# The final norm formed inside the expert blocks of a hybrid pooling, gMLP and mixture-of-experts layer

## The chip, the core and the metric

One core of a Trainium2 chip runs the whole kernel. Its engines are TensorE (PE in the profile, its weight loads PEld), VectorE (DVE), ScalarE (ACT), GpSimd (POOL) and SyncE (SP). Each takes its instructions in order from its own queue; they meet through semaphores, and transfers run on 16 DMA engines. The metric is device time in microseconds.

## What is computed

Inputs are 2048 rows of a prompt and 32 rows of a sample, 1024 wide, in float32. A layer of two mixers makes `h`, the residual stream, and `hn`, its norm; that part is hardly touched here. Then each row goes to the two best experts of its best group, and one last norm follows:

```python
    hn = rmsnorm(h, g_ffn).reshape(B * L, D)
    y = h + hier_moe(hn, w_group, b_group, w_router, b_router, w_gate, w_up, w_down).reshape(B, L, D)
# an expert, on rows xb_i of hn:  silu(xb_i @ w_gate[e]) * (xb_i @ w_up[e]), then @ w_down[e],
# weighted by the row's gate and added at the row's place
def rmsnorm(x, g):
    y = xf * lax.rsqrt(jnp.mean(xf * xf, axis=-1, keepdims=True) + EPS) * g.astype(jnp.float32)
# outputs: y_prompt = rmsnorm(hp, g_final), y_sample = rmsnorm(hs, g_final), and some state rows
```

There are 16 experts with 1024 x 512 gate and up matrices and a 512 x 1024 down matrix. A row's output is final only once both of its experts have been added.

## The kernel before

**Stages.** Phase one (TensorE's first 1200 us) makes h and hn, stores both to device memory (`h_dram`, `hn_dram`), and scatters each routed row's number and weight into a table of slots in memory (`slot_dram`, two fields). Phase three is the expert loop. Phase four, a block of its own, reads h back in tiles of 128 rows, norms it and stores the outputs.

**The expert loop.** The helper `experts` loops over 16 experts and, inside, over that expert's blocks of 128 rows; `peel` splits off the first block of an expert, in which the expert's weights are also split into a high and a low float32r part (`split`, `down`). Every engine runs this loop on its own, with semaphores between them. Every product is made of three matmuls (high x high, high x low, low x high: L1595 to L1597). Block j on TensorE: gate matmuls; up matmuls, in two halves, with the transposes of the first half of the hidden rows among them; `gu_done`; then `rows_of_x` (L1583), the transposes of the next block's rows, which wait for the gather into `x_rows`; then the down matmuls into `bankY`, which wait until the last block's `bankY` has been read. ScalarE evicts the high parts, the sigmoid and, in `weigh` (L1450), `bankY` times the routing weight into `y_rows`. VectorE makes the low parts and the two hidden products (L1563, and L1568 behind `gu_done`).

**GpSimd's part.** `fetch_and_add` (L1398) runs once per block. It waits until the transposes of block j are through, copies the indices of the next block, gathers its rows of hn (L1409), waits for the last scatter and for y, and scatters y with an addition in memory onto `h_dram` (L1417). `wait_apart` is a wait followed by a plain semaphore increment. SyncE loads the next expert's weights as the low parts release their places (L1365, L1368, L1371).

**The end.** The block of phase three closes; then SyncE issues nine loads (L1677), ScalarE squares with a running sum (L1701), VectorE takes the mean (L1719), GpSimd the power -0.5 (L1686), VectorE scales by root and g_final (L1714), ScalarE issues the stores (L1693).

Of the kernel before, what the change touches and what calls it, by code (L numbers as in the profile page):

```python
# [16 lines left out]
F32 = mybir.dt.float32  # L17
F32R = mybir.dt.float32r
BF16 = mybir.dt.bfloat16
# [6 lines left out]
P = 128  # L26
# [19 lines left out]
NEG = -3.0e38  # L46

# [101 lines left out]
def build(nc, x_prompt, x_sample, state_pool, g_mix, w_in, w_pool, pool_scale, g_v, w_spatial, b_spatial,  # L149
# [15 lines left out]
    slot_dram = nc.dram_tensor("slot_table", [P * NSLOT, 2], I32).ap()  # L165

    with outer:
# [18 lines left out]
        phase_four(nc, shared)  # L186


def phase_one(nc, v):
# [9 lines left out]
    with stack:  # L199
# [66 lines left out]
        pay = sb("pay", [P, 2, TM, 2], I32)  # L266
# [3 lines left out]
        empty = S_flat[:, D:D + 2 * NSLOT].rearrange("p (n o) -> p n o", o=2).bitcast(I32)  # L270
# [121 lines left out]
        N_SETUP = 13  # L392
# [100 lines left out]
        def _(pool):  # L493
# [4 lines left out]
            nc.gpsimd.memset(empty[:, :, 1:2], 0).then_inc(setup, 1)  # L498
            nc.gpsimd.iota(empty[:, :, 0:1], pattern=[[0, NSLOT], [0, 1]], base=SEQ + SAMPLE, channel_multiplier=1)\
# [246 lines left out]
        def _(dve):  # L746
# [192 lines left out]
            def place(ph):  # L939
# [41 lines left out]
                for r, span in ph.spans():  # L981
                    weight = pay[0:r, :, span, 1:2].rearrange("p c t o -> p c (t o)").bitcast(F32)
                    column = ph.token_column(span.start)
                    for c in range(2):
                        nc.vector.tensor_copy(pay[0:r, c, span, 0:1].rearrange("p t o -> p (t o)"),
                                              tok_all[0:r, column:column + span.stop - span.start])
# [306 lines left out]
def phase_three(nc, v):  # L1293
# [8 lines left out]
    with stack:  # L1302
# [10 lines left out]
        y = sb("y_rows", [P, D])  # L1313
        slots = sb("slots", [P, NSLOT, 2], I32)


        idx = sb("idx", [P, 2], I32)
        idx_1 = sb("idx_1", [P, 2], I32)
        idx_2 = sb("idx_2", [P, 2], I32)
        idx_out = sb("idx_out", [P, 2], I32)  # L1320
# [9 lines left out]
        moved = sem("moved")  # L1330
# [9 lines left out]
        y_read = sem("y_read")  # L1340
        y_out = sem("y_out")

        def experts(eng, per_expert, per_block, peel=False):


            with eng.Fori(0, NE) as e:
# [8 lines left out]
        with nc.Block() as block:  # L1355
# [26 lines left out]
            def _(pool):  # L1382

                pool.dma_start(slots[:, :, :], slot_dram.rearrange("(p n) o -> p n o", p=P)).then_inc(y_out, 16)
                nc.gpsimd.memset(spare[:, :], 0.0).then_inc(spare_ok, 1)

                for c in range(2):
                    nc.gpsimd.memset(y[:, c * HALF:(c + 1) * HALF], 0.0).then_inc(y_read, 1)
                for tile in (idx, idx_1):
                    nc.gpsimd.iota(tile[:, 0:1], pattern=[[0, 1]], base=SEQ + SAMPLE, channel_multiplier=1)\  # L1390
                        .then_inc(spare_ok, 1)
                    nc.gpsimd.memset(tile[:, 1:2], 0).then_inc(spare_ok, 1)
                nc.gpsimd.memset(sg[:, :], 0.0).then_inc(x_tr, 1)
                pool.wait_ge(spare_ok, 5)
                pool.wait_ge(y_out, 16)
                pool.wait_ge(tab_ok, 1)

                def fetch_and_add(col, j):  # L1398

                    wait_apart(pool, x_tr, j + 1, passed_pool)  # L1400
                    nc.gpsimd.tensor_copy(idx_2[:, :], idx_1[:, :]).then_inc(moved, 1)
                    wait_apart(pool, moved, 3 * j + 1, passed_pool)
                    nc.gpsimd.tensor_copy(idx_1[:, :], idx[:, :]).then_inc(moved, 1)
                    wait_apart(pool, moved, 3 * j + 2, passed_pool)
                    if col is not None:
                        nc.gpsimd.tensor_copy(idx[:, :], slots[:, col, :].rearrange("p n o -> p (n o)"))\
                            .then_inc(idx_ok, 1)
                        wait_apart(pool, idx_ok, j + 1, passed_pool)
                        nc.gpsimd.indirect_dma_start(out=x[:, :], out_offset=None, in_=hn_dram,  # L1409
                                                     in_offset=bass.IndirectOffsetOnAxis(ap=idx[:, 0:1], axis=0))\  # L1410
                            .then_inc(x_rows_in, 16)
# [337 lines left out]
```

## Time and profile before

| | |
|---|---|
| median of 3 runs | 2030.53 us (2030.23 to 2034.38) |
| the profiled execution | 2035.44 us, its span 2033.7 us |
| TensorE busy | 1882.4 us |
| VectorE busy | 973.5 us |
| ScalarE busy | 773.9 us |
| GpSimd busy | 280.6 us |
| mean granted TensorE clock | 0.958 |

Times in rows are microseconds from the span's start; a mean is in ns. A busy time counts an engine's instructions, not its waits. In a timeline the bracket at the end says how long the engine had been idle and whom it waited for ("issue": nothing that the profile shows). "DMA to landing" runs from the start of the instruction that issues a DMA to its last byte. The granted clock of TensorE is a share of 2.4 GHz: 1.00 or 0.50. Windows say what each engine did in a stretch.

### The profile page before, as it was taken

Reading aid. Unit: us, or ns where it says so; the run is one execution under the profiler, and the core shown is the slowest. Engines: PE = TensorE matmul, PEld = TensorE weight load, DVE = VectorE, ACT = ScalarE, POOL = GpSimd, SP = SyncE. Lnnn points to the kernel's source line nnn. Section 1 sums busy time; section 2 is a strip of 40 time slices with the busy share of each in tenths; the row PEclk is TensorE's granted clock in tenths of the full one; section 3 lists DMA queues with packets and bytes.
Section 4 is the critical chain, followed back from the end, with each engine's and each line's share of the span. In section 5 each row is a group of like instructions: output and inputs, shape, how many; then the busy total and the mean of one; then the engine's idle time right before and its main releaser. Section 6 shows DMA issues by size and latency. Waiting matters only on the chain. (4 is left out here: it accounts for less than half of the span.)

```text
span 2033.7 us, 28470 instructions
## 1 busy us (share of the span) xinstructions
PE 1882.4 (93%) x10232; PEld 1611.3 (79%) x10233; DVE 973.5 (48%) x1929; ACT 773.9 (38%) x1442; POOL 280.6 (14%) x387
## 2 busy tenths in 40 slices
PE   6799999999999999999999945999999999999980
PEld 4799997878888788888888744888888888888870
DVE  4533344455454654445453334554466454546424
ACT  3323233333333333334333213444455444536423
POOL 1000000000201001000001013222222222222223
PEclk9889999999999999999999957999999999999995
DMA  6312231522234332333232426566557575556428
GB/s 197 105 63 83 84 127 48 206 83 91 96 125 165 104 104 94 134 124 104 83 104 83 166 84 223 144 227 186 177 184 246 163 261 184 177 181 218 138 56 342
DMA packets 153430, 293.12 MB, mean 144 GB/s; under 512 B 9342, under 2 KB 75902, under 8 KB 153355
## 3 DMA queue, kind: packets, MB, share of 16 engines
q1 hardware_dynamic: 135930, 232.13, 32.5%
q0 software_dynamic: 15072, 51.45, 10.1%
q10 hardware_dynamic: 2352, 8.52, 1.0%
q8 instruction: 49, 0.80, 0.2%
q14 instruction: 27, 0.21, 0.0%
HBM read 243.02 MB, written 49.07 MB: 144 GB/s over the span
## 5 line engine op out<-in xcount | busy, mean ns | idle before, releaser
L62 PE MATMUL bank<-xT_hi,wh 128*128 128x512 f32 (+1 forms) x960 | 341.5, 356 | 12.3 <-DVE pa_lo L879 5.9
L63 PE MATMUL bank<-xT_lo,wh 128*128 128x512 f32 (+1 forms) x960 | 341.2, 355 | 0.0
L64 PE MATMUL bank<-xT_hi,wl 128*128 128x512 f32 (+1 forms) x960 | 340.0, 354 | 0.0
L748 DVE TENSOR_TENSOR wl<-raw,wh 128x512 fp32r<-128x512 f32 x352 | 219.3, 684 | 201.5 <-ACT wh L573 193.1
L1595 PE MATMUL bank<-gu_hi,ex_hi 128*128 128x256 f32 (+1 forms) x960 | 310.9, 324 | 4.5 <-DVE gu_lo L1505 4.5
L1597 PE MATMUL bank<-gu_hi,ex_lo 128*128 128x256 f32 (+1 forms) x960 | 306.8, 320 | 0.0
L1596 PE MATMUL bank<-gu_lo,ex_hi 128*128 128x256 f32 (+1 forms) x960 | 306.5, 319 | 0.0
L573 ACT ACTIVATE wh<-raw 128x512 fp32r<-128x512 f32 x352 | 192.0, 619 | 84.4 <-PE bank L1156 54.7
L62 PEld LDWEIGHTS bank<-xT_hi,wh 128*128 128x128 f32 x960 | 183.0, 191 | 41.2 <-issue 14.8
L64 PEld LDWEIGHTS bank<-xT_hi,wl 128*128 128x128 f32 x960 | 183.3, 191 | 25.4
L63 PEld LDWEIGHTS bank<-xT_lo,wh 128*128 128x128 f32 x960 | 183.1, 191 | 25.4
L1595 PEld LDWEIGHTS bank<-gu_hi,ex_hi 128*128 128x128 f32 x960 | 183.1, 191 | 24.6 <-DVE gu_lo L1505 8.2
L1596 PEld LDWEIGHTS bank<-gu_lo,ex_hi 128*128 128x128 f32 x960 | 183.3, 191 | 12.7
L1597 PEld LDWEIGHTS bank<-gu_hi,ex_lo 128*128 128x128 f32 x960 | 183.0, 191 | 13.0
L1505 DVE TENSOR_TENSOR gu_lo<-raw_gate_up,gu_hi 128x512 fp32r<-128x512 f32 x256 | 157.5, 685 | 1.2
L519 POOL TENSOR_TENSOR rs<-ms,half_neg 128x1 f32<-128x1 f32 (+1 forms) x51 | 33.9, 665 | 823.0 <-DVE ms L783 823.0
L1595 PE MATMUL bank<-dn_hi,hT_hi 128*128 128x512 f32 x320 | 134.0, 419 | 0.0
L1467 ACT ACTIVATE gu_hi<-raw_gate_up 128x512 fp32r<-128x512 f32 x240 | 128.2, 617 | 0.0
L1597 PE MATMUL bank<-dn_hi,hT_lo 128*128 128x512 f32 x320 | 125.6, 393 | 0.0
L1596 PE MATMUL bank<-dn_lo,hT_hi 128*128 128x512 f32 x320 | 125.6, 392 | 0.0
L628 ACT ACTIVATE S<-bank 128x512 f32<-128x512 f32 (+1 forms) x80 | 41.4, 517 | 212.1 <-PE bank L64 207.1
L1560 DVE TENSOR_TENSOR sg<-bank,sg 128x512 f32<-128x512 f32 x40 | 27.5, 688 | 181.2 <-ACT sg L1481 181.2
(228 smaller groups left out, 3154.1 us busy)
## 6 DMA issues: line engine op xcount, KB each, us to landing
raw<-in_w_in SPq DMA_DIRECT2D x56, 1024.0 KB
raw_gate_up<-in_w_gate SPq DMA_DIRECT2D x16, 2048.0 KB, 8.3
raw_gate_up<-in_w_up SPq DMA_DIRECT2D x16, 2048.0 KB, 13.7
raw_d<-in_w_down SPq DMA_DIRECT2D x16, 2048.0 KB, 12.7
raw<-in_w_out SPq DMA_DIRECT2D x16, 1024.0 KB
raw<-in_w_up_pool SPq DMA_DIRECT2D x16, 512.0 KB
raw<-in_w_up_gmlp SPq DMA_DIRECT2D x16, 512.0 KB
h<-in_x_prompt SPq DMA_DIRECT2D x16, 512.0 KB, 4.9
```

Source lines behind the costliest of these rows:

```text
L62: nc.tensor.matmul(out, lh, rh, start=(i == 0), stop=False)
L63: nc.tensor.matmul(out, lh, rl, start=False, stop=False)
L64: last = nc.tensor.matmul(out, ll, rh, start=False, stop=(i == n - 1))
L519: nc.gpsimd.tensor_tensor(rs[0:rows, col:col + 1], ms[0:rows, col:col + 1], half_neg[0:rows, :], ALU.pow).then_inc(done, 1)
L573: nc.scalar.activation(part(wh[par], q), part(raw[par], q), ACT.Copy).then_inc(w_hi, 1)
L628: nc.scalar.activation(S[:, 2 * kind + c, lo_:hi_], bankA[b][:, 0:hi_ - lo_], ACT.Sigmoid).then_inc(a_free[b], 1)
L748: lo = lambda out, x, hi: tt(out, x, hi.bitcast(F32), ALU.subtract)
L1467: nc.scalar.activation(gu[0][:, k, :], raw_gu[:, k, :], ACT.Copy).then_inc(e_hi, 1)
L1505: lo_half = lambda out, a, hi: tt(out, a, hi.bitcast(F32), ALU.subtract)
L1595: nc.tensor.matmul(out, a[0][:, ka, :], w[0][:, kw, cols], start=(n == 0), stop=False)
L1596: nc.tensor.matmul(out, a[0][:, ka, :], w[1][:, kw, cols], start=False, stop=False)
L1597: return nc.tensor.matmul(out, a[1][:, ka, :], w[0][:, kw, cols], start=False, stop=(n == total - 1))
```

## The change

No phase four. In each expert block VectorE adds the weighted `bankY` to a gathered tile of rows of h (`add`, into `z`), ScalarE squares z, VectorE takes the mean, GpSimd the power and VectorE scales (`scale`, into `final`). GpSimd stores z back to `h_dram` by a plain indirect store, gathers the next rows of h after it has landed, and scatters `final` twice: to y_prompt by field 0 of the slot table and to y_sample by a new field 2, where rows that do not belong to an output have an index beyond the bound and are dropped. So a row is written to the output by each of its two experts, and the later one holds. `add(n)` and `scale(n)` belong to block n-2; the first ones work on spare rows.

```diff
+FIELDS = 3
+NOWHERE = 1 << 20
-    slot_dram = nc.dram_tensor("slot_table", [P * NSLOT, 2], I32).ap()
+    slot_dram = nc.dram_tensor("slot_table", [P * NSLOT, FIELDS], I32).ap()
-        phase_four(nc, shared)
...
             def _(pool):
-                def fetch_and_add(col, j):
...
+                def rows_of_h():
+                    nc.gpsimd.indirect_dma_start(out=h_rows[:, :], out_offset=None, in_=h_dram,
+                                                 in_offset=bass.IndirectOffsetOnAxis(ap=idx_h[:, 0:1], axis=0))\
+                        .then_inc(h_rows_in, 16)
+                def rows_of_x(col, j):
+                    nc.gpsimd.tensor_copy(idx[:, :], slots[:, col, :].rearrange("p n o -> p (n o)"))\
+                        .then_inc(idx_ok, 1)
+                    wait_apart(pool, idx_ok, j + 1, passed_pool)
+                    nc.gpsimd.indirect_dma_start(out=x[:, :], out_offset=None, in_=hn_dram,
+                                                 in_offset=bass.IndirectOffsetOnAxis(ap=idx[:, 0:1], axis=0))\
+                        .then_inc(x_rows_in, 16)
+                def store_z(n):
+                    wait_apart(pool, z_ok, 2 * n, passed_pool)
+                    nc.gpsimd.indirect_dma_start(out=h_dram, in_=z[:, :], in_offset=None,
+                                                 out_offset=bass.IndirectOffsetOnAxis(ap=idx_h[:, 0:1], axis=0))\
+                        .then_inc(z_out, 16)
+                def store_final(n):
+                    wait_apart(pool, z_ms, n, passed_pool)
+                    nc.gpsimd.tensor_tensor(rsz[:, :], msz[:, :], half_neg[:, :], ALU.pow).then_inc(z_rs, 1)
+                    wait_apart(pool, final_ok, n, passed_pool)
+                    wait_apart(pool, moved_y, n, passed_pool)
+                    for to, field, last, landed in ((v["y_prompt"], 0, SEQ - 1, prompt_out),
+                                                    (v["y_sample"], 2, SAMPLE - 1, sample_out)):
+                        nc.gpsimd.indirect_dma_start(
+                            out=to[0], in_=final[:, :], in_offset=None, bounds_check=last, oob_is_err=False,
+                            out_offset=bass.IndirectOffsetOnAxis(ap=idx_y[:, field:field + 1], axis=0))\
+                            .then_inc(landed, 16)
+                def next_h(n):
+                    store_z(n - 1)
+                    wait_apart(pool, z_out, 16 * n - 16, passed_pool)
+                    wait_apart(pool, moved_y, n - 1, passed_pool)
+                    nc.gpsimd.tensor_copy(idx_h[:, :], idx[:, :]).then_inc(moved_h, 1)
+                    wait_apart(pool, moved_h, n - 1, passed_pool)
+                    rows_of_h()
+                def next_final(n):
+                    wait_apart(pool, prompt_out, 16 * n - 16, passed_pool)
+                    wait_apart(pool, sample_out, 16 * n - 16, passed_pool)
+                    nc.gpsimd.tensor_copy(idx_y[:, :], idx_h[:, :]).then_inc(moved_y, 1)
                 def per_block(e, lo, j):
...
-                    fetch_and_add(bass.ds(col, 1), j)
+                    next_h(j + 1)
+                    store_final(j)
+                    next_final(j + 1)
+                    wait_apart(pool, x_tr, j, passed_pool)
+                    rows_of_x(bass.ds(col, 1), j)
+                experts(pool, lambda e, lo: None, per_block, skip_first=True)
...
             def _(act):
-                        if k == KD + 6:
-                            weigh(lo)
                         nc.scalar.activation(gu[0][:, k, :], raw_gu[:, k, :], ACT.Copy).then_inc(e_hi, 1)
+                    square(lo + 1)
...
                         use_sigmoid_table(0)
-                        weigh(j)
+                        square(j + 1)
...
             def _(dve):
+                def add(n):
+                    dve.wait_ge(y_done, n)
+                    dve.wait_ge(h_rows_in, 16 * n)
+                    for c in range(2):
+                        cols = slice(c * HALF, (c + 1) * HALF)
+                        stt(z[:, cols], bankY[c][:, :], idx_h[:, 1:2].bitcast(F32), h_rows[:, cols],
+                            ALU.mult, ALU.add).then_inc(z_ok, 1)
+                def mean(n):
+                    dve.wait_ge(z_ss, n)
+                    ts(msz[:, :], ssz[:, :], 1.0 / D, EPS, ALU.mult, ALU.add).then_inc(z_ms, 1)
+                def scale(n):
+                    dve.wait_ge(z_rs, n)
+                    dve.wait_ge(moved_y, n)
+                    stt(final[:, :], z[:, :], rsz[:, 0:1], v["gf"][:, :], ALU.mult, ALU.mult).then_inc(final_ok, 1)
...
                     for k in range(2 * KD):
+                        if k == KD + 5:
+                            add(lo + 1)
...
+                    if not first:
+                        add(j + 1)
+                    mean(j + 1)
                     dve.wait_ge(sg_ok, j + 1)
...
                     tt(hid[:, 256:512], bankU[1][:, 0:256], sg[:, 256:512], ALU.mult).then_inc(hid_ok, 1)
+                    scale(j + 1)
                     down(1)
...
             def _(pe):
-                    pe.wait_ge(y_read, 2 * j + 4)
+                    pe.wait_ge(z_ok, 2 * j + 2)
```

Left out are the same calls for the last block behind each loop, two more memsets and an iota at the start, the third field in the routing code, and phase four, which goes whole.

## Rows read from the trace of the kernel before

**Rows 1.** The page: the span, and TensorE's busy time and share.
```profile
span 2033.7 us, 28470 instructions
...
PE 1882.4 (93%) x10232; PEld 1611.3 (79%) x10233; DVE 973.5 (48%) x1929; ACT 773.9 (38%) x1442; POOL 280.6 (14%) x387
```

**Rows 2.** Windows: stretch, length, busy us of each engine, granted clock, DMA share, GB/s.
```profile
1240.00:1977.00 737.00, 732.43 (x4322) 639.45 (x4320) 380.95 (x618) 356.27 (x642) 176.16 (x243) 0.99 0.60 188
1977.00:2034.00 57.00, 0.00 (x0) 0.00 (x0) 22.81 (x34) 20.16 (x36) 20.52 (x19) 0.52 0.81 308
1440.67:1458.83 18.16, 18.16 (x111) 15.95 (x109) 14.15 (x24) 13.52 (x25) 3.66 (x6) 1.00 0.43 143
1458.83:1477.31 18.48, 18.48 (x111) 15.91 (x109) 7.76 (x12) 6.75 (x12) 5.58 (x6) 1.00 0.97 313
```

**Rows 3.** Groups by line, 1200 to 2034 us: count, busy us, mean ns, idle.
```profile
L1560 DVE TENSOR_TENSOR sg<-bank,sg 128x512 f32<-128x512 f32 x40 | 27.5, 688 | 181.2 <-ACT sg L1481 181.2
...
L1714 DVE SCALAR_TENSOR_TENSOR out<-final,rs,gf 128x1024 f32<-128x1024 f32 (+1 forms) x17 | 21.7, 1278 | 2.6 <-POOL rs L1686 2.6
```

**Rows 4.** Timeline, a first and a second block: start, us, engine, line, operation [idle].
```profile
1454.37 1.98 DVE L1505 TENSOR_TENSOR gu_lo<-raw_gate_up,gu_hi 128x512 fp32r<-128x512 f32 x3
...
1455.30 1.93 POOL L1417 DMA_INDIRECT h_rows<-y_rows,idx_out  x1 [10.34 <-ACT y_rows L1455]
...
1458.83 1.03 PE L1587 MATMUL bank<-ident,x_rows 128*128 128x128 f32 x8
...
1460.04 1.26 POOL L1401 COPY idx<-idx 128x2 int32<-128x2 int32 x1 [2.80 <-PE bank L1587]
...
1467.40 0.18 POOL L1414 COPY idx_out<-idx 128x2 int32<-128x2 int32 x1 [2.21 <-DMA h_rows<-y_rows,idx_out]
...
1479.42 0.18 POOL L1406 COPY idx<-slots 128x2 int32 x1 [0.37 <-POOL idx L1403]
...
1480.41 0.99 POOL L1409 DMA_INDIRECT x_rows<-hn_rows,idx  x1 [0.81 <-POOL idx L1406]
```

**Rows 5.** The gather of x rows (L1409), all 41: issue to landing.
```profile
DMA to landing us min/median/max: 4.1/4.4/8.7
```

**Rows 6.** Timeline, last stage: one pow of GpSimd.
```profile
1995.75 0.57 POOL L1686 TENSOR_TENSOR rs<-ms,half_neg 128x1 f32<-128x1 f32 x1 [6.37 <-DVE ms L1719]
```

**Rows 7.** Timeline of GpSimd: the second of several scatters in a row.
```profile
1211.12 0.96 POOL L529 DMA_INDIRECT slot_table<-pay,dest  x1 [0.30 <-issue]
```

**Rows 8.** Timeline, start of the expert loop.
```profile
1231.82 0.18 POOL L1401 COPY idx<-idx 128x2 int32<-128x2 int32 x1 [4.46 <-issue]
...
1233.79 1.01 POOL L1409 DMA_INDIRECT x_rows<-hn_rows,idx  x1 [0.87 <-POOL idx L1406]
...
1238.31 1.94 PE L1587 MATMUL bank<-ident,x_rows 128*128 128x128 f32 x8 [32.35 <-DMA x_rows<-hn_rows,idx]
...
1244.77 0.79 PE L1595 MATMUL bank<-gu_hi,ex_hi 128*128 128x512 f32 x1 [4.53 <-DVE gu_lo L1505]
```

**Rows 9.** Timeline, last block.
```profile
1970.20 1.03 PE L1587 MATMUL bank<-ident,x_rows 128*128 128x128 f32 x8
1970.40 0.42 DVE L1568 TENSOR_TENSOR hid<-bank,sg 128x256 f32<-128x256 f32 x1 [0.24 <-PE bank L1597]
```

**Rows 10.** DMA issues, whole run: KB each, us to landing.
```profile
h_rows<-h SPq DMA_DIRECT2D x16, 512.0 KB, 3.3
```

**Rows 11.** The gather of x rows (L1409) at 1463.8 us, beside weight loads.
```profile
DMA to landing us min/median/max: 8.0/8.0/8.0
```

**Rows 12.** Windows of TensorE: length, busy us, granted clock, DMA share, GB/s.
```profile
1168.00:1169.00 1.00, 0.39 (x2) 1.00 0.00 0
1170.00:1171.00 1.00, 0.00 (x0) 0.74 0.00 0
1248.00:1250.00 2.00, 2.00 (x8) 0.75 0.15 59
```

**Rows 13.** The adding scatter (L1417): duration ns min/median/max.
```profile
L1417 POOL DMA_INDIRECT h_rows<-y_rows,idx_out x42: 1569/1611/3062, 1236.0 to 1979.2; - x42
```

More of the change, by code:

```diff
@@ L984, in place @@
                     for c in range(2):
-                        nc.vector.tensor_copy(pay[0:r, c, span, 0:1].rearrange("p t o -> p (t o)"),
-                                              tok_all[0:r, column:column + span.stop - span.start])
+                        for field, table in ((0, tok_all), (2, sample_all)):
+                            nc.vector.tensor_copy(pay[0:r, c, span, field:field + 1].rearrange("p t o -> p (t o)"),
+                                                  table[0:r, column:column + span.stop - span.start])
                     nc.vector.tensor_copy(weight[:, 0, :], parts[0:r, 0, span])
@@ L1339, in phase_three, with experts @@
         y_done = sem("y_done")
[L1340 to L1346, printed above, removed]
+        slots_in, h_rows_in = sem("slots_in"), sem("h_rows_in")
+        z_ok, z_ss, z_ms, z_rs, final_ok = (sem(n) for n in ("z_ok", "z_ss", "z_ms", "z_rs", "final_ok"))
+        z_out, prompt_out, sample_out = sem("z_out"), sem("prompt_out"), sem("sample_out")
+        def experts(eng, per_expert, per_block, peel=False, skip_first=False):
+            if skip_first:
+                hi = eng.value_load(blk_tab[0:1, NE:NE + 1], min_val=MINBLK, max_val=MAXBLK)
+                with eng.Fori(1, hi) as j:
+                    per_block(0, 0, j)
+            with eng.Fori(1 if skip_first else 0, NE) as e:
                 lo = eng.value_load(blk_tab[0:1, bass.ds(e, 1)], min_val=0, max_val=MAXBLK - 1)
@@ L1382, in _ @@
             def _(pool):
-                pool.dma_start(slots[:, :, :], slot_dram.rearrange("(p n) o -> p n o", p=P)).then_inc(y_out, 16)
+                pool.dma_start(slots[:, :, :], slot_dram.rearrange("(p n) o -> p n o", p=P)).then_inc(slots_in, 16)
                 nc.gpsimd.memset(spare[:, :], 0.0).then_inc(spare_ok, 1)
[L1387 to L1392, printed above, removed]
@@ new lines, in _ @@
+                rows_of_x(slice(0, 1), 0)
+                rows_of_h()
[6 more added lines that the diff above has]
+                    wait_apart(pool, moved_h, n - 1, passed_pool)
+                    rows_of_h()
@@ L1447, in rows_high, with square @@
                             .then_inc(ex_hi, 1)
-                rows_high(2, None)
-                def weigh(j):
-                    act.wait_ge(y_done, j + 1)
-                    act.wait_ge(moved, 3 * j + 6)
-                    for c in range(2):
-                        nc.scalar.activation(y[:, c * HALF:(c + 1) * HALF], bankY[c][:, :], ACT.Copy,
-                                             scale=idx_out[:, 1:2].bitcast(F32)).then_inc(y_read, 1)
+                rows_high(1)
+                def square(n):
+                    act.wait_ge(z_ok, 2 * n)
+                    nc.scalar.activation(sq[:, :], z[:, :], ACT.Square, accum_out=ssz[:, 0:1]).then_inc(z_ss, 1)
                 def split(e, lo):
@@ L1578, in _ @@
                 experts(dve, split, per_block, peel=True)
+                total = dve.value_load(blk_tab[0:1, 2 * NE - 1:2 * NE], min_val=1, max_val=MAXBLK)
+                add(total + 1)
+                mean(total + 1)
+                scale(total + 1)
             @block.tensor
```

158 lines of the change are left out of this document (46 added, 112 removed).

## The prediction, before the change was run

> **What bounds the kernel now.** I read the page first, then the stages by windows, then one block of the expert loop in order of time. The span is 2033.7 us and TensorE is busy for 93% of it [rows 1]. The windows show the two places that the change touches [rows 2]. In the expert loop (1240 to 1977 us) TensorE has 732.4 of 737 us of work at a granted clock of 0.99: nothing but TensorE sets the pace. A first block of an expert takes 18.16 us and a second one 18.48 us, both without a gap, although one has 14.2 us of VectorE work in it and the other 7.8. Behind the loop lie 57 us in which TensorE does nothing: the last weighted rows are added, h is read back, normed and stored. There are 40 blocks (L1560 runs once in each) [rows 3], and 16 of them are the first of one of the 16 experts.
>
> The one thing to see in the order of time is how much slack the gather of the next block's rows has. At present the rows of block j+1 are asked for as soon as block j's transposes are through, one whole block ahead: GpSimd issues at 1480.41 us, 3 us behind the transposes of 1477.31, the rows land 4.4 us later, and TensorE wants them some 15 us after the issue [rows 2, 4, 5]. So inside the loop it never waits for them.
>
> **What the change removes.** The last stage goes. The last matmul ends at about 1977 us, the span at 2033.7 [rows 1, 2]: 56.7 us. What stays behind the last matmul is a chain of its own: add (0.1 + 2 x 0.69), square (some 1.25, an estimate from L1714, which has the same size), mean 0.2, pow 0.3 + 0.57, scale 0.4 + 1.28, GpSimd's reaction 0.8, two scatters begun 1.3 apart, landing 3.7 behind the second, and 1 us to close: 12.3 us [rows 3, 4, 6, 7]. Saved: 44 us. At the start the first gather (1233.79) no longer stands behind the loop's address work (GpSimd idle 4.46 us before 1231.82) [rows 8]: 2.5 us saved, 0.5 us given back for longer tables and three more setup instructions. These small terms have one answer each; together -46 us.
>
> **What it adds on the engines.** Per block VectorE gets two 128x512 adds from PSUM (0.69 each by L1560), a scale of 128x1024 (1.28 by L1714) and one small instruction, some 2.8 us; ScalarE loses two evictions and gets one square, about nothing. With 14.2 of 18.2 us used even a first block has room [rows 2, 3]. Hidden, both. If that cover were gone, it would cost at most 2.8 us in each of 16 first blocks, 45 us.
>
> **What it moves, and this decides.** I wrote down who waits for whom in the new GpSimd loop. Iteration j does, in this order: store z, wait until it has landed, gather h; take the root, wait for the scale (final_ok j), scatter twice, wait until both have landed; and only then gather the x rows of block j (rows_of_x). The scale it waits for is scale(j), which stands in VectorE's block j-1 behind the second hidden product, and that waits for the end of the gate and up matmuls of block j-1. The gather that it releases is the one that TensorE wants at that same point of block j-1: rows_of_x comes right behind gu_done, and the down matmuls queue behind it. So what had a block of slack becomes a serial chain that starts where TensorE already needs its end. TensorE stands still for the whole chain, in all 40 blocks; ScalarE and VectorE have nothing of the next block to do meanwhile.
>
> Its length in a block that is not an expert's first, counted from where the transposes begin now (1970.20):
> - second hidden product ends at +0.62 [rows 9]; scale 0.1 + 1.28: +2.0 [rows 3]
> - GpSimd starts its DMA instruction 0.8 later (0.81 idle ahead of L1409) [rows 4]: first scatter at +2.8; it issues for 0.98, and 0.30 lies between two of them (L529) [rows 4, 7]: second at +4.1.
> - landing. The trace has no plain indirect store of 4 KB rows. Nearest: the gather of the same rows, 4.4 us; the direct store of the same bytes, 3.3 us; the adding scatter beside weight loads, 12.1 us (1455.30 to 1467.40) [rows 4, 5, 10]. I take the gather, the same queue and size. The second scatter drops nearly every row (all indices but the sample's are out of bounds), so it lands between +5.1 (nothing to move) and +8.5; the first lands at +7.2. I take +7.8 for both.
> - two copies and their waits up to the next issue: 0.1 + 0.18 + 0.38 + 0.18 + 0.81 = 1.65: gather at +9.45 [rows 4]
> - issue to TensorE's first transpose 4.52 us (1233.79 to 1238.31) [rows 8]: +14.0.
> Is the root there in time? The last block's transposes and down matmuls take 1970.2 to 1977, so gate and up take 18.48 - 6.8 = 11.7 us [rows 2, 9]. Add (1.5), reaction 0.8, landing 4.4, copy and next issue 1.1 + 1.0, pow 0.9 make 9.7: ready 2 us before the scale can start. So 24 x 14.0 = 336 us.
>
> In a first block the add stands late, at the 14th of 16 subtractions: three of them begin at 1454.37, 4.5 us ahead of the transposes (1458.83) [rows 4]. z is ready at -3.1, stored from -2.3, beside the loads of gate and up; a gather beside weight loads landed in 8.0 us instead of 4.4 [rows 5, 11]: +5.7. Then h is gathered (+6.8, issued +7.8), the root is there at +8.7, the scale ends at +10.3, scatters start at +11.1 and +12.8 (GpSimd is slowed beside VectorE's dn_lo, as the copy of 1.26 instead of 0.18 us shows [rows 4]), landed by +16.2, gather at +17.9, TensorE at +22.4. With a store that lands in 4.4 it is +18.8. I take 22: 16 x 22 = 352 us.
>
> **The clock.** Each such standstill is long enough for the granted clock to fall. TensorE stopped at 1168.4 us and had the lower level (0.50, 1.2 GHz) from about 1170.5; it began the loop's matmuls at 1244.77 at that level, the transposes at 1238.31 having raised nothing, and got 2.4 GHz at 1249 [rows 8, 12]. Each restart thus runs 4.2 us at half speed, 2.1 us lost, and transposes take 1.94 instead of 1.03 us [rows 8, 9]: 3.0 us, times 40 = 120 us. Bounds: 2 and 4.5 us.
>
> Sum: 336 + 352 + 120 - 46 = +762 us on 2033.7, a span of 2796. The profiled execution took 2035.44 us, 1.7 more than its span, and the median of the runs shown is 4.9 below it: 2796 + 1.7 - 4.9 = 2792. I say 2790 us.
>
> The bytes' own time is short: in the Trainium skill, "DMA: Bandwidth & Descriptors", "Anatomy of one DMA", a DMA issued from GpSimd costs about 2.0 us and the bytes at 436 GB/s. For these 512 KB that would be 3.2 us as an estimate; the trace has 4.4 and, beside loads, 8.0 for its gathers [rows 5, 11]. By the page the sum would be some 170 us lower, 2620; the trace decides.
>
> **The rivals.**
> - The gather of x is not held: TensorE finds its rows as now, because the root, the scale and the scatters run a block ahead of it. Then only the end changes: 2030.5 - 46, some 1985 us, and the change is faster. For it: all the new work fits beside TensorE. Against it: the order of GpSimd's queue, read above. The point of decision is a standstill of 46 / 40 = 1.15 us per block; a single gather's 4.4 us is already beyond it. Chance 3%.
> - The stores cost like the adding scatter of now, near 12 us beside loads, and out-of-bounds rows are slow to issue, 3 us as one scatter took at most [rows 4, 13]. Then a first block stands 4 us longer by its store and 1 by the issue, 27 us, a later one 17 by the issue and a landing 1 us later: 432 + 408 + 140 - 46 = +934, 2960 us. Against it: nothing is added in memory any more. Chance 15%.
> - Landing goes by the direct store (3.3 us), the second scatter costs only its issue and the root is not late in first blocks: 12 and 17 us: 288 + 272 + 110 - 46 = +624, 2650 us. Chance 17%.
> - The clock holds, as the trace would have to show by 1.00 across a standstill: 120 us less, 2670. The drop within 2.1 us speaks against [rows 12]. Chance 5%.
> - The forecast itself, 2700 to 2880 us: 60%.
>
> **How the numbers follow.** The range takes in the second and third rival, which are points with a spread of their own, and the clock's: 2600 to 2980. What is left out is the first rival and the far ends of the others, 15 to 20%. A measurement of this kernel can tell 0.2% from no change, 4 us. Faster only by the first rival: 0.03; within 4 us needs a standstill of just 1.15 us, 0.01; slower 0.96.
>
> **What would show it.** TensorE idle time ahead of the x transposes, released by the DMA into x_rows, 40 times, 13 to 15 us in later blocks and about 22 in first ones; GpSimd waiting for z_out, final_ok and the scatters' landing in turn; the clock at 0.50 from 2 to 3 us into each standstill until about 4 us into the down matmuls; no read of h after the loop and a tail of 12 us behind the last matmul; the same 18.4 us of TensorE work per block. It would be wrong if TensorE's idle time is released by anything but x_rows, above all z_ok (an add waiting for h), or if landing times are not those of the gather.

## The result, and the profile after

The changed kernel takes 2725.51 us (median of four runs, 2722.67 to 2726.7) against 2031.76 us (four runs, 2030.23 to 2034.38): a ratio of 1.3408, 95% interval 1.3392 to 1.3424. The forecast was 2790 us in a range of 2600 to 2980. So the direction and the mechanism hold, and the time is 64 us below the forecast, 9% of the rise. The page of the changed kernel, for [rows 1], with the granted clock in 40 slices:

```profile
span 2724.7 us, 28697 instructions
...
PE 1973.1 (72%) x10232; PEld 1682.5 (62%) x10233; DVE 1061.0 (39%) x2069; ACT 752.1 (28%) x1408; POOL 358.7 (13%) x487
...
PEclk9799999999999999957777788777777787788777
```

TensorE has the same 10232 matmuls, but its share falls from 93 to 72%, and in the loop's slices the clock is 0.7 to 0.8 of full speed. The view of waits over the whole run (who waits, for whom, us in total, times, longest):

```profile
POOL h_rows L1431 <- DVE z_rows L1596: 686.7, 40, 21.6
PE bank L1666 <- DMA x_rows<-hn_rows,idx: 672.1, 41, 29.6
...
POOL idx_h L1456 <- DMA h_rows<-z_rows,idx_h: 203.6, 40, 8.0
```

The second line is the cost: TensorE waits in 41 places for the gather into `x_rows`; less the 29.6 us ahead of the loop, 642.4 us in 40 blocks. The line above it is no second cost: GpSimd has issued the gather and waits for the next z, which needs TensorE's next block. Only 129 of its 686.7 us fall into TensorE's standstills; that the two totals are close says nothing. Windows of the changed kernel for [rows 2]: the loop, the tail, a later block and a first block, each from one row of transposes to the next:

```profile
1240.00:2710.00 1470.00, 823.69 (x4320) 711.11 (x4320) 488.52 (x779) 351.78 (x640) 273.90 (x360) 0.78 0.34 119
2710.00:2725.00 15.00, 0.00 (x0) 0.00 (x0) 1.34 (x2) 0.00 (x0) 2.58 (x3) 0.57 0.01 1
1306.91:1340.16 33.25, 20.94 (x108) 18.25 (x108) 6.43 (x11) 3.73 (x8) 6.12 (x9) 0.76 0.18 63
1340.16:1382.92 42.76, 20.53 (x108) 17.48 (x108) 19.68 (x31) 15.64 (x27) 8.01 (x9) 0.74 0.41 138
```

Blocks of 18.16 and 18.48 us have become 42.8 and 33.3 us. TensorE's own work went from about 18.4 to 20.5 to 20.9 us a block: that is the clock. The chain itself, in the last block (timeline; TensorE ends the up matmuls at 2686.88):

```profile
2687.26 1.27 DVE L1606 SCALAR_TENSOR_TENSOR final_rows<-z_rows,rsz,gf 128x1024 f32<-128x1024 f32 x1
...
2689.53 1.02 POOL L1442 DMA_INDIRECT out<-final_rows,idx_y  x1 [5.54 <-DVE final_rows L1606]
2690.85 0.98 POOL L1442 DMA_INDIRECT out<-final_rows,idx_y  x1 [0.30 <-issue]
2693.25 0.18 POOL L1463 COPY idx_y<-idx_h 128x3 int32<-128x3 int32 x1 [1.42 <-DMA out<-final_rows,idx_y]
2693.38 0.19 POOL L1421 COPY idx<-slots 128x3 int32<-128x3 int32 x1
2694.40 1.00 POOL L1424 DMA_INDIRECT x_rows<-hn_rows,idx  x1 [0.83 <-POOL idx L1421]
...
2698.92 1.97 PE L1666 MATMUL bank<-ident,x_rows 128*128 128x128 f32 x8 [12.04 <-DMA x_rows<-hn_rows,idx]
```

Scale, two scatters, their landing, two copies, gather, transposes: in the order that the prediction wrote down, 12.0 us instead of 14.0. In a first block (GpSimd alone; TensorE stops at 1728.53) the store of z and the gather of h stand ahead of it:

```profile
1725.53 1.83 POOL L1431 DMA_INDIRECT h_rows<-z_rows,idx_h  x1 [21.50 <-DVE z_rows L1596]
1735.14 0.19 POOL L1456 COPY idx_h<-idx 128x3 int32<-128x3 int32 x1 [7.78 <-DMA h_rows<-z_rows,idx_h]
1736.14 0.98 POOL L1416 DMA_INDIRECT h_of_block<-h_rows,idx_h  x1 [0.81 <-POOL idx_h L1456]
1737.14 0.59 POOL L1437 TENSOR_TENSOR rsz<-msz,half_neg 128x1 f32<-128x1 f32 x1
1740.16 2.07 POOL L1442 DMA_INDIRECT out<-final_rows,idx_y  x1 [2.42 <-issue]
...
1746.24 1.00 POOL L1424 DMA_INDIRECT x_rows<-hn_rows,idx  x1 [0.83 <-POOL idx L1421]
```

The x gather is issued 17.7 us after TensorE stopped (forecast 17.9). The transposes followed at 1750.42.

**The sum, closed.** The span grew by 2724.7 - 2033.7 = 691.0 us: 642.4 of standstill, -3.75 at the start (the first transposes come at 1234.56 instead of 1238.31 [rows 8]; in the next three runs of changed kernels they come at 1232.61 to 1236.91, so a microsecond or two of this is scatter), -39.2 at the end, and a remainder of 91.6 us, 2.3 per block, in which TensorE works but more slowly.

### The profile page after: what moved, and what is told of

It is laid out like the page before. It is cut to its first block, busy times and chain, and to the rows that moved or that the text cites. A ratio compares the mean times of both kernels' runs of the same rounds, so it can differ in the third digit from the quotient of the medians.

```text
span 2724.7 us, 28697 instructions
## 1 busy us (share of the span) xinstructions
PE 1973.1 (72%) x10232; PEld 1682.5 (62%) x10233; DVE 1061.0 (39%) x2069; ACT 752.1 (28%) x1408; POOL 358.7 (13%) x487
## 4 chain that ended last, share of the span: by engine, by line
PE 21%; DMA 15%; issue 7%; DVE 4%; POOL 4%; ACT 2%; ACTq 1%; POOLq 1%; DVEq 0%
DMA x_rows<-hn_rows,idx 6%; PE bank L1674 6%; PE bank L1675 6%; PE bank L1676 6%; DMA h_rows<-z_rows,idx_h 5%; DMA out<-final_rows,idx_y 3%; PE bank L1666 3%; ACT gu_hi L1516 2%; POOL out L1442 2%; DVE final_rows L1606 2%; DVE gu_lo L1555 1%; DVE z_rows L1596 1%; PE bank L1680 1%; POOL h_of_block L1416 1%; POOL rsz L1437 0%
## 5 line engine op out<-in xcount | busy, mean ns | idle before, releaser
L1666 PE MATMUL bank<-ident,x_rows 128*128 128x128 f32 x328 | 80.7, 427 | 672.1 <-DMA x_rows<-hn_rows,idx 672.1
L1666 PEld LDWEIGHTS bank<-ident,x_rows 128*128 128x128 f32 x328 | 64.3, 224 | 680.6 <-DMA x_rows<-hn_rows,idx 650.5
L1674 PEld LDWEIGHTS bank<-gu_hi,ex_hi 128*128 128x128 f32 x960 | 182.6, 190 | 28.9 <-DVE gu_lo L1555 12.4
L1555 DVE TENSOR_TENSOR ex_lo<-bank,ex_hi 128x512 fp32r<-128x512 f32 x82 | 52.7, 685 | 329.1 <-ACT ex_hi L1500 329.1
L1674 PE MATMUL bank<-dn_hi,hT_hi 128*128 128x512 f32 x320 | 156.6, 489 | 0.0
L1500 ACT ACTIVATE ex_hi<-bank 128x512 fp32r<-128x512 f32 x82 | 44.4, 595 | 395.8 <-PE bank L1666 395.8
L1555 DVE TENSOR_TENSOR hT_lo<-bank,hT_hi 128x256 fp32r<-128x256 f32 x80 | 33.9, 423 | 301.4 <-ACT hT_hi L1541 253.1
L1431 POOL DMA_INDIRECT h_rows<-z_rows,idx_h x40 | 52.6, 1316 | 686.7 <-DVE z_rows L1596 686.7
```

The costliest lines, as they stand in the source:

```text
L1555: lo_half = lambda out, a, hi: tt(out, a, hi.bitcast(F32), ALU.subtract)
L1666: last = nc.tensor.transpose(bankX[c][:, k * P:(k + 1) * P], x[:, (4 * c + k) * P:(4 * c + k + 1) * P], ident[:, :])
L1674: nc.tensor.matmul(out, a[0][:, ka, :], w[0][:, kw, cols], start=(n == 0), stop=False)
```

## The experiments

Two theories were set against each other throughout: that the cost is the order of GpSimd's queue, so that moving the x gather gets it back; or that it is the added traffic, the added work or the clock, which an order can't mend. Unless said otherwise a run is one profiled execution, with a run of the kernel before on the same chip beside it.

**One. The x gather moved ahead of the final scatters.**

```diff
                     next_h(j + 1)
+                    wait_apart(pool, x_tr, j, passed_pool)
+                    rows_of_x(bass.ds(col, 1), j)
                     store_final(j)
                     next_final(j + 1)
-                    wait_apart(pool, x_tr, j, passed_pool)
-                    rows_of_x(bass.ds(col, 1), j)
```

> One change: in GpSimd's block the gather of x rows moves from behind the final scatters to ahead of them (behind the gather of h). All transfers and all arithmetic stay. Theory (the chain final scale, scatters, landing, gather holds TensorE): a later block then stands about 2.8 us instead of 12.4 (store of z lands about 7 us into the block, h and x are gathered behind it, x is there 14.5 us into a block that asks for it at 11.7), a first one about 14 instead of 22: 24 x 2.8 + 16 x 14 = 290 us of standstill instead of 642, so about 2350 us (2310 to 2390, by how often the clock still falls). Rival (more bytes and more indirect transfers are what costs): order changes nothing, 2700 to 2750 us.

2374.0 us (before: 2030.0), 351.5 less than the changed kernel. Nothing is left out and nothing is added; the order alone is worth half of the loss. TensorE's wait, whole run:

```profile
PE bank L1666 <- DMA x_rows<-hn_rows,idx: 339.9, 41, 29.5
```

310 us are left in the loop, mainly the first blocks' 14 to 15 us, where the gather still stands behind the store of z and its landing. The same bytes move, so for these 351.5 us contention is not the cause.

**Two. TensorE kept busy while it waits**, by matmuls whose results nobody reads.

```diff
                     last.then_inc(gu_done, 1)
+                    pe.wait_ge(e_lo, SPLITS * e + 2 * KD + 1)
+                    for i in range(88 if first else 46):
+                        nc.tensor.matmul(bankX[0][:, :], xT[0][:, 0, :], dn[0][:, 0, 0:HALF], start=True, stop=True)
                     rows_of_x(16 * j + 32)
```

> TensorE does useless 128x512 matmuls while it waits for the x rows: 46 (10.5 us) in a later block, 88 (20 us) in a first one, into a bank that is overwritten afterwards. Theory of the clock (each restart at the half level costs about 2.3 us per block): the granted clock stays at 1.00 through the loop and the time falls by 80 to 100 us, to about 2635 us. Rival (what is left beside the standstill is not the clock but slower hand-overs): unchanged within 10 us, 2715 to 2735.

2670.1 us: 55.4 less. More work on TensorE makes the kernel faster, and in the window of the loop the clock is back:

```profile
1240.00:2650.00 1410.00, 1332.53 (x6831) 1119.23 (x6832) 488.12 (x778) 352.46 (x641) 273.95 (x360) 0.99 0.36 125
```

The clock is a real part of the loss, but what keeping it up gives back is below both the 80 to 100 us expected and the remainder of 91.6 us. From one set of transposes to the next, 24 later blocks go from 788.0 to 746.1 us in all (1.75 each), 16 first ones from 676.4 to 660.8 (0.97 each), 57.4 us in all. In the first block of the loop and of the last expert the filler was longer than the chain and no wait was left. Elsewhere the chain kept its length: from the end of the up matmuls to the next transposes a later block takes 12.36 us, against 12.34 without filler. What shrank is TensorE's own work from the transposes to that point, 821.9 to 758.3 us over the 40 blocks. Part of what is missing can be seen: the filler ends before the chain, and in eight blocks behind a remaining wait of 2.0 to 4.2 us the granted clock was still 0.91 to 0.92 and the work took 19.8 to 20.6 us, against 18.2 to 19.0 in the others (the loop's first, 19.9, stands behind the start's wait). The rest of the difference to 91.6 us is not separated.

**Three. One scatter less.** The scatter to y_sample and all waits for it are left out, so y_sample is not written.

```diff
-                    for to, field, last, landed in ((v["y_prompt"], 0, SEQ - 1, prompt_out),
-                                                    (v["y_sample"], 2, SAMPLE - 1, sample_out)):
+                    for to, field, last, landed in ((v["y_prompt"], 0, SEQ - 1, prompt_out),):
```

> The second final scatter, into the sample's output, is left out, and so are the waits for it; y_sample is not written. It measures the disputed cost of a scatter that drops nearly all its rows. If it lies on the chain with its issue and landing: 1.3 us less per block, 52 us, 2673 us. If the first scatter lands last anyway: 0 to 10 us less.

2694.6 us: 30.9 less, between the two expectations, but not all of it lies in the blocks. By the traces the 16 first blocks are 16.7 us shorter in all (1.04 each), the 24 later ones 10.3 (0.43 each), and the tail behind the last matmul is 4.4 us shorter; the rest is the scatter of the start. The dropped scatter's own 1.28 us (0.98 and the 0.30 ahead of it) are partly hidden by the landing of the one before it. GpSimd with one scatter:

```profile
1760.23 1.04 POOL L1441 DMA_INDIRECT out<-final_rows,idx_y  x1 [4.17 <-issue]
1763.78 0.18 POOL L1461 COPY idx_y<-idx_h 128x3 int32<-128x3 int32 x1 [2.51 <-DMA out<-final_rows,idx_y]
```

3.55 us from the issue to the copy, against 3.72 with two (2689.53 to 2693.25 above). The tail's part is in the close of the loop's block of code, where GpSimd's queue stands in a DRAIN, an instruction that no busy time counts: duration in ns (min, median, max) and start, with two scatters and with one:

```profile
L1373 POOLq DRAIN  x1: 7822/7822/7822, 2716.6 to 2716.6; - x1
L1373 POOLq DRAIN  x1: 4392/4392/4392, 2688.1 to 2688.1; - x1
```

**Four. The kernel before without its last stage**: the prize. y_prompt and y_sample are not written.

```diff
         phase_three(nc, shared)
-        phase_four(nc, shared)
```

> The kernel before without its last stage (y_prompt and y_sample are not written). It measures alone what the removal of the last stage is worth, the prize of the change. Expected 2031 - 45 = 1986 us: last scatter issued at 1979.2 in before's trace, landing 5.4, a few us to close. Rival: the closing of a block costs as much as a stage does, then only 30 us are won, 2000 us.

1991.6 us, 38.4 under the kernel before on that chip, between the 1986 expected and the rival's 2000; GpSimd's DRAIN takes 3.74 us at its close. The most that forming the norm in the blocks can win is some 38 us, less its own tail. The changed kernel without standstills and clock comes out near it: 2724.7 - 642.4 - 91.6 = 1990.7 us of span, against 1989.6 measured here. That is partly chance: its loop starts 4.6 us earlier (1234.56, here 1239.20) and its tail is 5.3 us longer (17.5, here 12.2).

**Five. The x gather first in GpSimd's block**, as before, with an index tile `idx_p` of its own, so that it waits for nothing of h or y.

```diff
+                def next_x(col, j):
+                    wait_apart(pool, x_tr, j, passed_pool)
+                    nc.gpsimd.tensor_copy(idx_p[:, :], idx[:, :]).then_inc(moved_p, 1)
+                    wait_apart(pool, moved_p, j, passed_pool)
+                    rows_of_x(col, j)
...
+                    next_x(bass.ds(col, 1), j)
                     next_h(j + 1)
```

> The gather of x rows becomes the first thing of GpSimd's block, as in the kernel before, with one more index tile and one more small copy. Theory: TensorE's wait for x rows goes (near 0 of 642 us). What is left is a second chain that the trace of after hides under the first: in an expert's first block VectorE's scale stands ahead of dn_lo and waits for the root, which comes some 9 us behind gu_done (store of z lands at +6.6, gather of h issued +7.6 to +8.6, root +9.2, scale to +10.6, dn_lo to +11.8). TensorE then stands 9 us in each of 16 blocks and nowhere else: 1992 + 16 x (9.4 + 2.3) = 2180 us. Rival (x was all of it): 1992 to 2000 us.

2176.3 us, 549 less than the changed kernel, with the x waits gone. What was below them comes out (waits of TensorE in the loop):

```profile
PE bank L1680 <- DVE dn_lo L1561: 137.7, 16, 10.5
```

This is a second chain, 8.6 us in each of 16 first blocks: store of z, h, root on GpSimd, then `scale`, which stands on VectorE ahead of the low parts of the down matrix. The rival that order alone brings 1992 to 2000 falls.

**Six to eight. Three moves against that second chain**, each on top of the last: `scale` to the end of VectorE's block; the landing of the final scatters waited for one block later; the root right behind the issue of z's store.

```diff
-                    scale(j + 1)
                     down(1)
...
+                    scale(j + 1)
+                    dve.drain()
```

> As the run before, and VectorE's scale moved to the end of its block, behind dn_lo and the low parts of the next rows. Theory: the 9 us in first blocks go; next in line is the x gather of the second block, which now is issued only after the first block's final scatters have landed (some 16.5 us behind gu_done, there at +21 where TensorE asks at +18.4): 16 x 3 = 45 us, 2040 us (2015 to 2065). Rival (the root's lateness hits VectorE's next block just as hard, because VectorE waits in the same place in its queue): little gained, 2100 to 2180.

2156.9 us; the expectation of 2040 missed. The wait that it named came at its size (x in the loop: 46.1 us, forecast 45), but two others came with it. The time lies in the rival's range, and its cause only in part: in the loop VectorE waits 33.3 us for the root and 87.7 us for h. Waits of TensorE:

```profile
PE bank L1673 <- DMA x_rows<-hn_rows,idx: 75.9, 28, 29.8
PE bank L1687 <- DVE hid L1643: 43.2, 15, 3.9
PE bank L1681 <- DVE gu_lo L1561: 28.3, 16, 4.5
```

A later scale makes later scatters, and GpSimd waits for their landing before it comes to the next x gather; behind that, VectorE waits for h.

```diff
                     next_x(bass.ds(col, 1), j)
+                    next_final(j)
                     next_h(j + 1)
                     store_final(j)
-                    next_final(j + 1)
```

> As the run before, and GpSimd waits for the landing of the final scatters only at the start of the next block, behind the x gather. Theory: the x gather comes some 2.5 us earlier, so that only about 1 us is left in first blocks: 16 us over the floor of 1992, 2010 us (1992 to 2030), level with or a little faster than the kernel before (2030). Rival (something else than the landing holds the second block): as the run before.

2093.8 us: 63 less, but the expectation of 2010 missed. The x waits are gone (34.1 us in 3 places, 29.6 of it the start). The run also has two small transfers at the start, which stand in for the landings that the loop's first block waits for. VectorE still waits 68.4 us for h.

```diff
                 def store_final(n):
-                    wait_apart(pool, z_ms, n, passed_pool)
-                    nc.gpsimd.tensor_tensor(rsz[:, :], msz[:, :], half_neg[:, :], ALU.pow).then_inc(z_rs, 1)
...
                     store_z(n - 1)
+                    wait_apart(pool, z_ms, n - 1, passed_pool)
+                    nc.gpsimd.tensor_tensor(rsz[:, :], msz[:, :], half_neg[:, :], ALU.pow).then_inc(z_rs, 1)
```

> As the run before (x gather first, scale late, landing late: 2094 us, of which VectorE waits 46 us for the root and 68 us for rows of h), and GpSimd takes the root right behind issuing the store of z instead of behind its landing and the next gather of h. Theory: VectorE's waits for the root go, TensorE no longer stands for low parts of the next expert's weights; what is left is the late h in second blocks: 2094 - 30 to 50, some 2050 us (2035 to 2065). Rival (the time over the floor of 1992 us hangs on h alone): 2080 to 2095.

2096.5 us (two runs; ratio to before 1.032, 1.03 to 1.0341): nothing gained, as the rival had it. The root waits vanished and the wait for h grew in their place, from 68.4 to 122.8 us (waits of VectorE in the loop):

```profile
DVE z_rows L1608 <- DMA h_of_block<-h_rows,idx_h: 122.8, 15, 9.1
```

It is mostly h: the add of a first block ends late, and its store, landing and the next gather of h are not through when the block behind it comes to its add, which stands ahead of the hidden products on VectorE.

**Nine. In later blocks the add stands behind the first hidden product**, square and mean behind it.

```diff
-                    if not first:
-                        add(j + 1)
-                    mean(j + 1)
+                    if first:
+                        mean(j + 1)
                     dve.wait_ge(sg_ok, j + 1)
...
                     tt(hid[:, 0:256], bankU[0][:, 0:256], sg[:, 0:256], ALU.mult).then_inc(hid_ok, 1)
+                    if not first:
+                        add(j + 1)
```

> As e8_root_early, and in blocks that are not an expert's first the add (and with it square and mean) stands just ahead of the second half of the hidden rows instead of at the block's start, so that h has some 8 us more to arrive. Theory: no engine that TensorE needs waits for h any more; what is left is the floor, 1992 us, and small delays: 1990 to 2010 us, faster than the kernel before by 1 to 2%. Rival (the added 2.8 us of VectorE work per block and the greater number of transfers cost something of their own): 2020 to 2050, level with before.

2035.6 us (seven runs, 2031.4 to 2043.7; ratio 1.0025, 1.0004 to 1.0045): 61 less. The expectation of 1990 to 2010 missed, the time is the rival's. Most later blocks are at their work (18.0 to 18.6 us; nine take 18.9 to 19.5). First blocks take 20.4 us; TensorE waits there for the split of the next weights:

```profile
PE bank L1691 <- DVE gu_lo L1568: 26.6, 16, 4.5
```

**Ten. The scale of later blocks inside the block**, with the mean behind the first hidden product, the add one step earlier (not in the cut below); in first blocks the scale stays at the end.

```diff
                     if not first:
-                        add(j + 1)
+                        mean(j + 1)
+                        scale(j + 1)
                     down(0)
```

> As e9_add_late (2035 us: each first block takes 20.4 instead of 18.2 us because VectorE's scale at the end of the block ahead pushes the split of the next expert's weights back). Now, in blocks that are not an expert's first, add stands behind the gate product and mean and scale behind the first hidden product, where VectorE waits for TensorE anyway; in first blocks scale stays at the end. Theory: the split starts as early as in the kernel before; first blocks fall from 20.4 to about 18.5 to 19 us: 2035 - 16 x 1.6 = 2009 us (1995 to 2015), about 1% faster than the kernel before. Rival (VectorE's added work is the limit wherever it stands): 2025 to 2040.

2040.0 us (five runs; ratio 1.0036, 1.0022 to 1.0049): missed. The late split is gone except at the start (4.5 us once), but the scale now waits about 1.1 us for the root, in VectorE's queue ahead of the low part of the hidden rows. TensorE's line for it names no releaser:

```profile
PE bank L1692 <- issue: 20.1, 24, 2.1
```

**Eleven. The scale behind the second hidden product**; two small start-up transfers are issued together instead of one after the other.

```diff
                     if not first:
                         mean(j + 1)
-                        scale(j + 1)
                     down(0)
...
                     tt(hid[:, 256:512], bankU[1][:, 0:256], sg[:, 256:512], ALU.mult).then_inc(hid_ok, 1)
+                    if not first:
+                        scale(j + 1)
```

> As e10_scale_inside (2040 us), where the trace shows that scale, put ahead of the low part of the hidden rows, starts 1.1 us late for the root and holds that low part back, so that TensorE starts its down matmuls about 0.9 us late, 24 times. Now scale stands behind the second hidden product, and two small transfers at the start are no longer waited for one after the other. Theory: later blocks lose nothing (18.0 to 18.5 us), first ones some 1 us (VectorE has 14.2 + 1.4 us there and the next block's start hides scale): 1992 + 16 + 5 = 2013 us (2005 to 2022), 1% faster than the kernel before. Rival (VectorE's tail of a later block holds the split of the next expert wherever scale stands): 2028 to 2040, no gain.

2021.6 us (five runs, 2019.3 to 2024.5) against 2032.5 (nine runs): a ratio of 0.9948, 0.9935 to 0.9962. It beats both kernels, with every piece of the change kept. The expectation (2013, 2005 to 2022) holds. Window of its loop and largest wait of TensorE in it:

```profile
1240.00:2000.00 760.00, 745.61 (x4320) 641.19 (x4320) 481.12 (x775) 348.07 (x636) 284.61 (x396) 1.00 0.66 230
...
PE bank L1700 <- DVE hid L1652: 12.4, 13, 1.6
```

The clock is 1.00 and 14.4 of 760 us are idle. What keeps it from 1991.6 us, against the trace of experiment four: the block behind each expert's first takes 18.5 to 20.5 us instead of 18.5, 16.1 us in all; the first blocks take 18.7 to 19.1 us instead of 18.2 (the loop's first 19.4 instead of 19.8), 9.4 us in all; the eight others 2.7 us; and the tail is 17.9 us where experiment four has 12.2, with a DRAIN of 7.98 us instead of 3.74. In those second blocks VectorE still waits 35.2 us for h and TensorE 12.4 us for the hidden rows, so the late h of experiment eight is smaller, not gone.

The two edits were made together. Some 6 of the 18 us between runs ten and eleven lie in the loop's first block (25.46 to 19.37 us), where run ten has a copy of GpSimd that took 4.01 us (last section). Run nine has the same start-up as ten and no such copy (19.92 us), so moving the copy by other means might have done the same.

## Why the prediction was right, and where a size was off

- **What bounds the kernel, and which order decides.** Right. The x gather stood behind the scatters' landing, TensorE waited for `x_rows` in all 40 blocks, with no other releaser of size. Experiment one moved only that call and took away 351.5 us.
- **Later blocks**, 24 x 14.0 = 336 us. Measured 296.2, or 12.34 each (12.0 to 12.8). The steps up to the second scatter fit: +4.1 forecast, +3.97 in the last block. Mis-sized is the term "landing". I took the gather's 4.4 us for a scatter, landed by +7.8; the copy behind it ran at +6.37. By the trace the first scatter of a pair lands 3.4 us behind its issue (median), the second 2.2. Rival three's direct store (3.3 us [rows 10]) was the nearer row. The rest is the two copies, which run back to back: +1.15 to the gather's issue, not 1.65.
- **First blocks**, 16 x 22 = 352 us. Measured 346.2, most of them 21.5 to 22.2; the first of the loop 19.9, the last expert's 17.0, one 24.9. The chance in it: of the two landings of z's store, 22.4 us with loads and 18.8 without, I took nearly the first, and it held in 15 of 16 blocks. Only in the last expert's, with no weights left to load, does the store land in 4.2 us, and TensorE stands 17.0. Otherwise it comes out near by cancelling errors within 1.2 us: store issued at -3.0 (forecast -2.3), h's gather at +7.6 (+7.8), first scatter at +11.6 (+11.1), second at +14.0 (+12.8), x gather at +17.7 (+17.9).
- **The clock**, 40 x 3.0 = 120 us. Measured 91.6 as what is left over in the sum, 2.3 per block, of which experiment two gave back 55. The mechanism is right (clock 0.78 in the loop, 0.99 with filler). One step failed: "at 0.50 from 2 to 3 us into each standstill". The windows of the last standstill (TensorE stopped at about 2686.9; length, busy, clock, DMA share, GB/s) show full speed for 4.8 us:

```profile
2687.00:2688.00 1.00, 0.00 (x0) 1.00 0.00 0
2691.00:2692.00 1.00, 0.00 (x0) 0.86 0.90 369
2692.00:2693.00 1.00, 0.00 (x0) 0.50 0.46 156
2701.00:2702.00 1.00, 1.00 (x4) 0.52 0.00 0
2702.00:2703.00 1.00, 1.00 (x7) 1.00 0.00 0
```

  The 2.1 us read from [rows 12] was one instance. Over the 40 standstills the granted clock fell 2.0 to 5.3 us behind TensorE's stop, in three of them within 3 us. With 12 us standstills the fall comes in time either way. The restart ran at the low level only until about 2702, 3.1 us behind the transposes and 1.5 us into the down matmuls, while the block at 1750.42 needed 4.4 us of down matmuls; I took [rows 8]'s 4.2 for all of them.
- **Start and end**, -46 us. Measured -43.0: -3.75 instead of -2.0, within the scatter of the start, and -39.2 instead of -44. The tail behind the last matmul (about 2707.15) is 17.5 us, not 12.3: the second scatter's issue ends at 2715.44, and 9.3 us follow to the end of the span. The mis-sized term is "1 us to close". The scatter had landed 2.1 us behind its issue, at 2716.5 (I had 3.7); then GpSimd's queue stood 7.82 us in the DRAIN shown under experiment three. In the kernel before that DRAIN takes 3.74 us (at 1985.3), with one scatter 4.39, with two 7.82 to 7.99 in every run; what it waits for no run shows. Engines' rows in the tail:

```profile
2707.28 1.41 DVE L1596 SCALAR_TENSOR_TENSOR z_rows<-bank,idx_h,h_of_block 128x512 f32<-128x512 f32 x2 [3.36 <-PE bank L1676]
...
2710.85 1.28 DVE L1606 SCALAR_TENSOR_TENSOR final_rows<-z_rows,rsz,gf 128x1024 f32<-128x1024 f32 x1 [0.79 <-POOL rsz L1437]
2713.12 1.03 POOL L1442 DMA_INDIRECT out<-final_rows,idx_y  x1 [2.31 <-DVE final_rows L1606]
2714.46 0.98 POOL L1442 DMA_INDIRECT out<-final_rows,idx_y  x1 [0.30 <-issue]
```

- **"Even a first block has room"**: right for the changed kernel only because TensorE stood still. With the waits taken away the added VectorE work costs first blocks 2.3 us each where the scale pushes the weights' split back (experiment nine), and some 0.6 us each in experiment eleven.
- **The terms together**: -40 landing and copies, -6 first blocks, -28 clock, +3 start and end make -71 us; 762 - 71 = 691, the measured growth of the span. The forecast had put the median 6 us below its span (2796 to 2790), and it lies 0.8 above it: hence 64 us and not 71.

**The rivals.** That x is not held (1985 us) fell by the waits. That scatters cost like the adding one (2960) fell: they land in 2.8 us (median of both kinds). The direct store's price (2650) was right for the landing and wrong for first blocks. That the clock holds fell in the changed kernel's own window, 0.78. DMA issues, whole run (count, median us to landing):

```profile
out<-final_rows,idx_y POOLq DMA_INDIRECT x82, 2.8
x_rows<-hn_rows,idx POOLq DMA_INDIRECT x41, 4.3
h_of_block<-h_rows,idx_h POOLq DMA_INDIRECT x41, 4.2
h_rows<-z_rows,idx_h POOLq DMA_INDIRECT x40, 4.9
```

The Trainium skill, "DMA: Bandwidth & Descriptors", "Anatomy of one DMA", gives an estimate of 3.2 us for these bytes. The store of z with no weight loads beside it (3.3 us, at 1318.81) and the first scatters (3.4) agree with it, the gathers' 4.3 does not; the scatters' 2.8 is over both kinds, half of them with nearly nothing to move. The estimate that the prediction built on it (2620) was 105 us too low.

## What to carry to other kernels

An in-order queue that prefetches must not wait for a landing, or for another engine's late result, ahead of the prefetch: write down, for each wait moved ahead of a prefetch, at which point of which block its releaser runs, and compare it with where the prefetch is needed. Taking a last stage of 40 us into a loop pays only if each of 40 blocks loses less than 1 us by it; here that took seven steps, several of which only uncovered the next chain. When a wait vanishes and the time stays (experiment eight), look for the wait that grew by as much.

## What had not been expected of the hardware

- The store of z landed in 3.3 us alone (at 1318.81), in 4.4 to 5.2 in the block behind an expert's first, where some weight loads still run (4.4 at 1762.40), and in 9.1 to 9.6 beside the full loads (9.3 at 1725.53); from the gather of before I had 4.4 and 8.0.
- A scatter with nearly all its rows dropped still costs its issue, 0.98 and 0.30 us on GpSimd: 1.04 us net in a first block, 0.43 in a later one, and 3.4 us of DRAIN at the close.
- Small work on GpSimd can be held by VectorE for microseconds. In experiment ten a copy of 128x3 numbers, 0.18 us elsewhere, took 4.01 us beside an unbroken run of subtractions with two inputs in SBUF (SBUF is the memory on the chip that the engines share; timelines of GpSimd and VectorE):

```profile
1242.49 4.01 POOL L1433 COPY idx_p<-idx 128x3 int32<-128x3 int32 x1 [6.33 <-issue]
...
1238.54 7.91 DVE L1568 TENSOR_TENSOR gu_lo<-raw_gate_up,gu_hi 128x512 fp32r<-128x512 f32 x13
```

  The copy ends at 1246.50, the run at 1246.45. It is no single case: experiment seven has one of 4.21 us, and every copy of over 0.6 us in the traces of the loop ends 0.04 to 0.05 us behind the end of a VectorE instruction. The Trainium skill, "SBUF — State Buffer", "Who interferes with whom", has the two share a port pair, as an exclusive lock, and a VectorE instruction with two SBUF inputs contend with a GpSimd instruction that reads SBUF. The trace agrees on the block, and here it lasted over several of VectorE's instructions.
- The granted clock held for 2.0 to 5.3 us of idleness over the 40 standstills, 4.8 in the last one; 2.1 in [rows 12].
